# Another order of the input projection's blocks: four delta-rule blocks ahead of three RWKV blocks, with the engines' orders redrawn

### Which function is being tuned?

```python
y = _rmsnorm(x, norm_mix) @ w_in                    # 2048 -> 4112 (delta rule) + 3360 (RWKV)
o_gdn = _gdn_group(y[..., :GDN_COLS], ...)           # needs Q, K, V, Z of a head
o_rwkv = _rwkv_group(y[..., GDN_COLS:], ...)         # needs R, K, V of a pair
x = x + concat(o_gdn, o_rwkv) @ w_out
x = x + cross_attention(rmsnorm(x), rmsnorm(mem), wq, wk, wv) @ wo
x = x + mlp(rmsnorm(x))
# ... then second_block(x, w_in_2, w_out_2, ...)
```

### What was edited?

Before, `w_in` is streamed as the low-rank block, three RWKV blocks (R, K, V of pairs 0 to 3), four delta-rule blocks (Q, K, V, Z of heads 0 to 3), four for heads 4 to 7, three RWKV blocks for pairs 4 to 7. After, heads 0 to 3 come ahead of pairs 0 to 3; the second eight blocks stay. The strings of the four engines for this stage are redrawn. The steps themselves, their number (675 `b`, 210 `g`, 240 `r` on TensorE) and everything behind this stage stay the same. On TensorE the count of groups of neighbouring `b` goes from 274 to 252, and the string ends with 13 steps of `r` in a row where it ended with `5br14b`.

```diff
-IN_ORDER = (("rw", 0), ("rw", 2), ("rw", 4), ("gdn", 0), ("gdn", 2), ("gdn", 4), ("gdn", 6),
+IN_ORDER = (("gdn", 0), ("gdn", 2), ("gdn", 4), ("gdn", 6), ("rw", 0), ("rw", 2), ("rw", 4),
             ("gdn", 1), ("gdn", 3), ("gdn", 5), ("gdn", 7), ("rw", 1), ("rw", 3), ("rw", 5))
...
         "tensor": (
-            "28bg9bg9b2r88br6br3br2br2br5brbrbr2br3br6brbr3brbr2brbrb2rbr2br2brbr3brbr3br5b2r24br2b2r25br9br4br4b"
...
-            "brbrb2rbrbrbrbrbrbrbrb2r5br14b"
+            "28bg9bg9b2r122bgb2g7b2g2bg2bgbgbgbg2bgbgbgbgbgbgbgbgbgbg2b2gbgbg6bg57brb3g3br2br3brbgrg3brgbrbrgbr"
...
+            "rgbrgbr2grbrgbrgbrb2rbg6br2b2r3br3br2br2brbr3brbrbrbr2brbrbrbrbrbrb13r"
         ),
         "scalar": (
...
-            "s3ko"
...
+            "4rs3gsg3rgsrgsrgsrkgs3krgsrsgrs2g2rsr2gs2gsgsrks3kr3s3rsr2s4rsks3k2r2sorsrsorsrsorskrs3k5ro"
         ),
         "vector": (
...
-            "6rgs6rgs2rgsg2rg2rsgsrsrsrsrsr2s2rs2rs2rs4rs2rs3rsrso2so2so2so"
...
+            "s3rs6rs5rs3r2s4rsosrsorsrsorsrs16ro"
         ),
```

More of the change, by code:

```diff
@@ L190 @@
-            "rgbrgb2rbr2brbgbr2bgr2gbrbrbr2b2r2g2bg3bgbrgbg2rgbg5brgbg2bg2brbgbrbgbgbrgbr5brg3brg2brgbr2gbrgbrgbr"
-            "2brg2brbgr2grb2r2brbr2gbrbrg2brbrgbrgbg2rgbgbg2bgbrbg2r2bg3bgbrg2bg2brbgbgbrgb2gbrgbr4bgbr2brbrgbrbr"
-            "bgr2gr2brbrbgrgbrg2rbrgbrgbrgbrgbrgbrgbrgb2rgbgbgbrgb2rgbg2bgbrg2b2gbrgbrg2brbr2bgrbrbrbrbrbrbrbr2br"
-            "brbrb2rbrbrbrbrbrbrbrb2r5br14b"
+            "28bg9bg9b2r122bgb2g7b2g2bg2bgbgbgbg2bgbgbgbgbgbgbgbgbgbgbg2b2gbgbg6bg57brb3g3br2br3brbgrg3brgbrbrgbr"
@@ new lines @@
+            "gbrgbrbrgbg2brg2brgbr2br2b2rbr2brgbrgbrgbgrbrgbrgb2rgbgb2gbg2brg2b2r7br24bg4br2bgr2g3br3brbg18bgbgrb"
+            "rg2brgbrgbrgbrgbrgbrgbgr3brgbrgb2rgrbrgbrgbrgbrgbr2gbrgb2rg7bg6br2b2r8brb3g3br2br3brbgrg3brgbrbrgbrg"
+            "brgbrbrgbrgbrgbrgbrgb2rgrbrgbrgbrgbgrbrgbr2b2rgb2gbgbg4br3b2rg7br3b3gbr2br4bgr2brg2brgbrbgrbgbrgrbrg"
+            "brgbrgbrgbrgbrgb2rgbrgbrgbrgbrgbgbr2grbgrb2rg6bg2br2b2r8brb3g3br2brbr2br2g4bgrbrbrgbrgbrgbrbrgbrgbrg"
+            "brgbrgb2rgrbrgbrgbrgbgrbrgbrgb2r2gbgbg4br2b2rbg6br2b3g2br4brbg3brgbr3bgrbrbrgbrg4brgbrbrgbrgbrgbrgbr"
@@ L194 @@
+            "gb2rgrbrgbrgbrgbgrbrgbrgb2r2gbgbg4br2b2rg8brb3gbr3brgbgbrgrg2brgbrgbrgbrgbrgbrgbgbrgbrbrgbrgbrgb2rgb"
+            "rgbrgbr2grbrgbrgbrb2rbg6br2b2r3br3br2br2brbr3brbrbrbr2brbrbrbrbrbrb13r"
         ),
         "scalar": (
-            "3sk2sk3s2k2gsrsgr5sksk7sksk7sksks3rsrs4r2s3r2srkryskyrys2ysyrysyrs3rsr2sksk2ysr2ysys2ysysr2sksk2ysys"
-            "y3r2sysyrysyskrysk2y2rs2yrgysygryg2rsgrsr5gsr2gsrgr2gsrgk2r2gryskygygysgysygysyg2s3gsrgs3gkgrsk2ysys"
-            "ygygsys2ysgsg3rsgrkskygys2ys2gysygygsy2g2rsg2rsgsr2grkrsky2gysy3gs2yr2yrsy2grsgrgrsgrg3rs3gs2gkrgskr"
@@ L199 @@
-            "g2sgs3r2gsrs5gs4rsgkgs3k3rsg2rgsrgrsgr2grsg2rgr2gsgsgsr2gkrs2kg2k2g3kgk3rgkr2k2g4rgsg3rsgrsrgr2gsrgs"
-            "r2grgs2rgrsgk2gs3ksr5grs3gs4rsgs4rgsg2rsrkgs3krgsr2grgsgrgsr2grgs3r4gsgs2grgrsgks3kg3rsrgs4r2gs3g2rs"
-            "rgsg2rsr2grgsrk3grgs3k3rgsgsgsgsrgrsgs2g3rsrkgs3kgs4r2g2s2rgsrsrsrsrks3krsrs2rsr3srsrks3k2so2so2sosk"
-            "s3ko"
+            "3sk2sk3s2k2gsrsgr5sksk2ysys2ysysysy2sksk2ysys2ysysysy2sksk2ysys2ysysysy2skysk3ysygs2ygsy2g2s5gs2gsgk"
+            "gsk2gs3gs3gsg4sksk7sksks3rsrgsg4rg2s3r4gsrgrgrgsrkgyskyrygysr2ys2ryrygs3gsr2grgsgsg3rsrksk2ysys2ysys"
@@ L203 @@
+            "ysys4rgs2gksk2ryrs2y3gs2ysysysy2grsr2grsgrkyg2yrsk2yg2yrsyg3r2gs4gsrgsr3srk2rskrgsg4rg2s3r4gsrgrgrgs"
+            "rgrsgrg3rsgk2gs3kgrgsr3g2srs3rs3gs4rsgk2g3rs2kg2krgkr2kgkgkrkrgkrgrgs2rgr2gs3gsgrgr3s3rsrkgs3k4r2gs3"
+            "rs5gs2rgrgsrgrsgrg3rs3gs2gkr2grs3kg2s4rs3gs4rs3gs3r2gsrkrgs3krgsrgrsgrg3rs3gs2gr2grsg2srk2rs3krgs2gs"
+            "4rs3gsg3rgsrgsrgsrkgs3krgsrsgrs2g2rsr2gs2gsgsrks3kr3s3rsr2s4rsks3k2r2sorsrsorsrsorskrs3k5ro"
         ),
         "vector": (
-            "8skg2rsrgsrgrg22srsrs6rs5rs5rs4rsrsyr2ys2ysyrysyrsrsrs2rs2rsrysyrysyrysyrysys2rs2rs2rsy2rsyrysyrsy2s"
@@ L206 @@
[L206 to L210, removed]
@@ L211 @@
-            "6rgs6rgs2rgsg2rg2rsgsrsrsrsrsr2s2rs2rs2rs4rs2rs3rsrso2so2so2so"
+            "8skg2rsrgsrgrg5sys2ys2ysysysy3sys2ys2ysysysy3sys2ys2ysysysy3sysysysys2gs2gs4gsgs2gs2gsgs3gs2g13srsr2"
+            "gs6rs7rg2rs2r2gsg4rs4g2rsgyrygysyrysyrysyg2rgsrg3rgs5rg2rsrgrg3rsrgsysyrysyrysysysyrgsrgrg3rs5rs4r2g"
+            "ysygyrsyrysysysyrgsr4gsrgrsgrygysrygyrsg2rgrs2rgrsrgrg2r2gs2rs2rs4rsr2gs6rs7rg2rs2r2gsg4rs4g2rsgrgrs"
+            "grgrsrgrg2rs5rgsrgrgrgsrg2rs3rgsg3rs10r2gs2rgrsrg3rsr2k4g2kr2kgr2krgrgrgsg2rgs2rg2rsrgrg2rg2rgs2rs4r"
@@ L212 @@
+            "sr2gs6rs11r2gs2g3rsrgs3g2rsgrgrsgrgrsrgrg2rs2rg4rgrgsrg2rsrg2rsr2g2rs8rgrgs2rgs2rg2rs4rgs3grsrsgrgrs"
+            "grgrsrgrg2rs2rg4rgrgsrgrgs4rsr2gs5rs5rgrgs2rgrsrg2rs4g4rsgsrgsrgsrsgrsgrsgs2rgrs2rsr4gs4rs2rsrs5rsrg"
+            "s3rs6rs5rs3r2s4rsosrsorsrsorsrs16ro"
         ),
         "gpsimd": (
-            "12rgrg2r2grgr7gr3g3r3grgrgrgrgrgr3grg2r2g2rgrg2r3grgrg2r3g5r4gr2gr2g6rgr6grg4rg2rgrgr5g4rg6r"
+            "8grg2rg2rgrgrgr2grg3r2grgrgrgrgr2g2rg2rg2rgrgrgr2grgr2g3rgrg2rgr3g4r2grg2rgrgr2grgr2g3rg2rgrgr2grgr2"
@@ L215 @@
+            "g2rgrgrgrgrgrg10r"
         ),
```

### What did one profiled run look like?

One profiled execution on the slowest core, in us unless ns is written; L12 is line 12 of the kernel. 1 busy time (PEld: TensorE's weight loads), 2 busy tenths in 40 slices (PEclk: granted clock), 3 DMA queues, 4 the chain that ended last, 5 costly groups with the idle time before them and its releaser, 6 DMA issues.

```text
span 2376.4 us, 42745 instructions
## 1 busy us (share of the span) xinstructions
PE 2338.5 (98%) x18613; PEld 2104.9 (89%) x18613; DVE 1373.3 (58%) x1986; ACT 1064.9 (45%) x1648; POOL 159.6 (7%) x199
## 2 busy tenths in 40 slices
PE   7999999999999999999999999999999999999998
PEld 7999999988887788998998998998997999989986
DVE  5478675665566455445545445445455556657676
ACT  5445444444443344344443443443444445445452
POOL 0010212211221000000010000000000000000000
PEclk9999999999999999999999999999999999999999
DMA  6545444524443486435655555565555555565653
GB/s 243 179 146 183 141 148 158 169 92 133 140 134 121 146 282 204 158 125 189 220 184 193 191 189 192 187 194 192 183 194 177 186 183 189 179 201 174 181 181 124
DMA packets 233399, 414.78 MB, mean 175 GB/s; under 512 B 28449, under 2 KB 49588, under 8 KB 232052
## 3 DMA queue, kind: packets, MB, share of 16 engines
q1 hardware_dynamic: 213900, 385.39, 50.6%
q10 hardware_dynamic: 19312, 26.65, 3.3%
HBM read 401.43 MB, written 18.44 MB: 177 GB/s over the span
## 4 chain that ended last, share of the span: by engine, by line
PE 95%; DVE 3%; ACT 1%; issue 1%; DMA 0%; POOL 0%; SPq 0%; ACTq 0%; DVEq 0%; POOLq 0%
PE bank L734 48%; PE bank L737 32%; PE bank L1578 1%; PE bank L1588 1%; PE bank L1585 1%; PE bank L2014 1%; DVE weights_rest L695 1%; PE bank L2030 1%; ACT weights_head L688 1%; PE bank L1905 1%; PE bank L2022 1%; PE bank L1921 1%; PE bank L1289 1%; PE bank L1283 1%; PE bank L1561 1%
## 5 line engine op out<-in xcount | busy, mean ns | idle before, releaser
L695 DVE TENSOR_TENSOR weights_rest<-weights_raw,weights_head 128x1024 fp32r<-128x1024 f32 (+1 forms) x696 | 848.3, 1225 | 694.5 <-ACT weights_head L688 693.6
L688 ACT ACTIVATE weights_head<-weights_raw 128x1024 fp32r<-128x1024 f32 (+1 forms) x696 | 735.2, 1057 | 1017.7 <-PE bank L734 541.7
L734 PE MATMUL bank<-operand_head,weights_head 128*128 128x256 f32 x1968 | 578.5, 294 | 4.1 <-DVE weights_rest L695 2.2
L734 PE MATMUL bank<-operand_head,weights_rest 128*128 128x256 f32 x1968 | 548.8, 279 | 0.0
L734 PE MATMUL bank<-operand_rest,weights_head 128*128 128x256 f32 x1968 | 548.7, 279 | 0.0
L734 PEld LDWEIGHTS bank<-operand_head,weights_head 128*128 128x128 f32 x1968 | 369.2, 188 | 26.0 <-issue 10.7
L734 PEld LDWEIGHTS bank<-operand_rest,weights_head 128*128 128x128 f32 x1968 | 369.7, 188 | 0.5
L734 PEld LDWEIGHTS bank<-operand_head,weights_rest 128*128 128x128 f32 x1968 | 369.5, 188 | 0.0
L734 PE MATMUL bank<-second_operand_head,weights_head 128*128 128x256 f32 x1280 | 359.7, 281 | 0.0
L734 PE MATMUL bank<-second_operand_rest,weights_head 128*128 128x256 f32 x1280 | 357.5, 279 | 0.0
L734 PE MATMUL bank<-second_operand_head,weights_rest 128*128 128x256 f32 x1280 | 357.1, 279 | 0.0
(11 more groups left out here) (393 smaller groups left out, 2351.2 us busy)
## 6 DMA issues: line engine op xcount, KB each, us to landing
weights_raw<-in_w_in_dram SPq DMA_DIRECT2D x120, 1024.0 KB, 5.2
weights_raw<-in_mlp_w_up_dram SPq DMA_DIRECT2D x64, 1024.0 KB, 5.1
weights_raw<-in_mlp_w_down_dram SPq DMA_DIRECT2D x64, 1024.0 KB, 5.0
weights_raw<-in_w_out_dram SPq DMA_DIRECT2D x32, 1024.0 KB, 5.1
weights_raw<-in_xattn_wk_dram SPq DMA_DIRECT2D x16, 1024.0 KB, 6.2
weights_raw<-in_xattn_wv_dram SPq DMA_DIRECT2D x16, 1024.0 KB, 5.5
weights_raw<-in_xattn_wq_dram SPq DMA_DIRECT2D x16, 1024.0 KB, 5.0
weights_raw<-in_xattn_wo_dram SPq DMA_DIRECT2D x16, 1024.0 KB, 5.0
```

The costliest lines, as they stand in the source:

```text
L688: self.act.activation(head, raw, ACT.Copy).then_inc(self.head_made, 1)
L695: self.dve.tensor_tensor(rest, raw, head.bitcast(F32), ALU.subtract).then_inc(self.rest_made, 1)
L734: m = pe.matmul(bank[:, o:o + T], w[:, k, c * P:(c + 1) * P], x[:, kt, :], **kw)
```

### How fast was the old version?

| | us |
|---|---|
| median of 3 runs | 2378.31 |
| the profiled execution's own time | 2377.69 |
| its span | 2376.4 |
| PE busy | 2338.5 (98%) |
| DVE busy | 1373.3 (58%) |
| ACT busy | 1064.9 (45%) |
| POOL busy | 159.6 (7%) |

### What happened to the run time?

| | before | after |
|---|---|---|
| median, us (7 runs each, same chip) | 2378.63 | 2387.30 |
| range, us | 2377.71 to 2381.32 | 2387.00 to 2388.76 |
| span of the profiled execution | 2376.4 | 2385.8 |
| mean granted clock | 0.998 | 0.994 |

A forecast was written before the change was run, and what follows sets the result against it. The prediction took TensorE to bound the kernel where the change acts. It summed 2378.3 - 4.6 (turns) + 9.2 (bare tail) = 2382.9 us, and said 2382.5 as some old waits may go, range 2373 to 2391.

The forecast's parts named there:

- the norm ahead of the last transpose: Near the end of pair 7: eight short steps of 0.2 to 0.4 us and their handovers, estimated at 4.2 us.
- the direction: Whole kernel: slower by over 0.2% had chance 0.45, within 0.2% 0.34, faster by over 0.2% 0.21.
- the idle time of the tail: Last 13 steps of pair 7, now bare: TensorE sits through the other engines' replies, adding 9.2 us.
- the three chunks: Pair 7's last steps: VectorE steps between each chunk's products leave TensorE about 1.15 us idle, 3.5 us in all.
- the rest where it said 1.5: Pair 7's last steps: the four copies and sums around the chunks cost about 1.5 us.
- nothing is added behind the tail: Projection after pair 7: it has enough K tiles that don't need pair 7, so 0 us is added.
- the interior: TensorE's string ahead of the tail: equally dense as before, its waits staying at a few us.
- the saving on turns: TensorE turning between stream and small steps: 22 fewer turns at 0.21 us each, saving 4.6 us.
- The other side: Whole kernel: bare tail costs only 4 us, most of 8 us interior waits vanish, about 2372 us; faster had chance 0.21.

### Why the prediction came out as it did

**The main cause.** The change is slower by 8.7 us mainly because TensorE's string now ends with 13 dependent steps of the last RWKV pair in a row, with no piece of the weight stream between them. In the changed kernel TensorE waits 9.04 us in ten holes there (4.29 us of it for the norm ahead of the last transpose) and falls to the half clock. With the same 13 steps made bare in the old order of the blocks, by the ends of the strings alone, the kernel took 2390.91 us against 2378.19 us. With those steps covered by eight pieces of the next projection, and the wait that this brought at a PSUM bank removed, the changed kernel took 2376.14 us against 2387.30 us: with its end covered, the new order as a whole is no slower than the old one, though it idles 4.7 us more ahead of the tail.

**Right: the direction and the idle time of the tail.** The prediction put 9.2 us on the replies of the other engines, from VectorE steps of 0.29 and 0.35 us and the norm; the trace after has 9.04 us, 4.29 us for the norm where 4.2 us was estimated, 3 x 1.15 us for the three chunks as predicted (0.77 and 0.38 us each), and 1.3 us for the rest where it said 1.5. The time lay in the range of 2373 to 2391 us, but 4.8 us over the predicted 2382.5 us. Two terms were missing and one was too small, and that they cancelled in part was luck.

**Left out: the clock.** Nothing in the sum said that an idle TensorE also gets slower. The granted clock was 0.50 from 835 us to nearly 852 us. By the starts and durations this costs some 2.6 us within the tail (the steps of pair 7 that run at 0.69 us in place of 0.43 us and so on) and 1.9 us in the first pieces of the projection behind it, where matmuls start 0.43 us apart and not 0.23 us: 4.5 us together. The statement that nothing is added behind the tail was wrong by those 1.9 us. With useless matmuls in the holes, 35 in all, the clock stayed at 1.00 in the tail and the kernel took 2383.76 us, 3.5 us less.

**Wrong: the interior.** The prediction took the rest of the two strings to be equally dense and expected the waits between 50 us and the tail to stay at a few us. They grew from 6.4 to 11.1 us (50 to 828.4 us); of the 11.1 us, 7.4 us are three kinds of steps of pairs that wait for VectorE. The strings show less room, which fits these waits, though no run tests it alone: after its low-rank steps pair 0 goes on 262 pieces into the stream, and not 134, because its R, K and V blocks now come after the four of the delta rule, so the eight pairs share the last 413 of 675 pieces where they had 541. The heads gain no room for it. Head 0's result overwrites a K row that pair 0 must have read first (the delta rule's "out" step waits for pair 0's "shift1"). In the changed kernel TensorE's last step of head 0 is at 188.21 us, but VectorE writes its result only at 227.61 us, right behind pair 0's shifts:

```profile
225.81 0.48 DVE L1189 SCALAR_TENSOR_TENSOR rw_rkv_tanh_or_inverse<-rwkv_rkv,rw_columns,rw_rkv_tanh_or_inverse 128x255 f32<-128x255 f32 x1
...
227.61 0.48 DVE L1473 SCALAR_TENSOR_TENSOR rwkv_rkv<-bank,gdn_half_norm,gdn_head_qkvz 128x256 f32<-128x256 f32 x1
```

So "heads first" is really head 0 first and the rest tied to the pairs, with 57 pieces of bare stream before pair 0. That this crowding is why the string had to end bare fits the counts and this row; a version with the heads' results in a place of their own wasn't tried.

**Undersized: the saving on turns.** The prediction priced a turn of TensorE from the weight stream to a small step and back at 0.21 us and allowed 22 fewer of them, 4.6 us. The traces give more. The projection by `w_out` begins at 840.10 us before and at 847.73 us after, 7.6 us later; idle time in the tail (9.0), clock in the tail (2.6) and idle time in the interior (4.7) are 16.3 us, so some 8.7 us were saved. TensorE's busy time over the whole kernel says the same: it fell by 4.4 us although the half clock put some 4.5 us on it, so the same instructions took 8.9 us less. That all of it comes from turns isn't shown. Beyond the 4.6 us, part lies on the side of the small steps: in the changed kernel a group of sixteen 64-column matmuls holds TensorE mostly for 0.47 or 0.52 us when another small step follows and for 0.56 or 0.61 us when a piece does. By that 22 turns give some 2 us, and the rest, again some 2 us, is not settled.

Put together: 9.0 (idle in the tail) + 4.5 (clock) + 4.7 (interior) - 8.7 (saved) - 0.4 (a short stop at 841.90 us that only the kernel before has) = 9.1 us, against 9.4 us between the two spans. Since the 8.7 us were found by subtraction, only what comes behind the start of the projection tests this sum: 1.9 - 0.4 = 1.5 us there, against 9.4 - 7.6 = 1.8 us. The prediction had 9.2 - 4.6 = 4.6 us more, which it rounded down to 4.2; the missing clock and interior, 9.2 us together, stand against 4.1 us of saving that it didn't count.

**The other side.** The way to a faster kernel was a tail of only 4 us and interior waits that vanish, 2372 us. Neither happened. The changed kernel with its tail covered and the new bank wait removed, 2376.14 us, is faster than the old one by 0.13%, its interior waits still at 11.1 us.

### What carries over to other kernels?

Where a serial chain is hidden in a stream, look at where the chain ends relative to the stream: the last steps without cover cost the sum of the other engines' replies, and here the clock as well (9.0 and 4.5 us). Cover can be borrowed from the next stage, but then look at what that stage's first result waits for: here eight borrowed pieces opened a new hole of 3.4 us at a PSUM bank. And before a producer is moved ahead, check whether its results share memory with something that must be read first.

### What did the runs show of the hardware?

- TensorE went to half clock with holes that were each short. In the changed kernel it was busy for 4.13 of the 6.60 us from 828.4 us, the longest single hole was 0.77 us, and from 835 us the clock was 0.50. It came back shortly before 852 us, after the stream had begun again at 847.7 us. With the bare tail in the old order of the blocks it came back to 1.00 once between 824 and 828 us, while TensorE stood in the 4.30 us wait for the norm (busy for 0.53 of these 4 us, mean clock 0.93), and was at 0.50 again from 828 to 832 us. In the kernel with the covered tail, busy for 19.63 of 21.60 us, it stayed at 1.00.
- The Trainium skill, TensorE: Matmul & The Clock Gate, in "HAM oscillation — how this bites in real kernels", describes waits between bursts of matmuls after which the next burst starts at half rate. The trace agrees roughly for the one hole of 3.4 us in the kernel with the tail covered but the bank wait left: the stream went on at 864.08 us at the full clock, and from about 865.1 us to 868.4 us its starts were 0.43 us apart. The section speaks of long gaps; here the clock also fell among holes of at most 0.77 us.
- The Trainium skill, TensorE: Matmul & The Clock Gate, in "Wait — 56ns, not 53.3ns?", gives starts 426.7 ns apart for 512 columns at the lower clock and 215.7 ns at the full one. The trace has 0.43 us, as the page says, and 0.23 us, a little more than it says.
- Useless matmuls, 35 of 0.226 us, in the holes of a chain made the kernel 3.5 us faster: the clock stayed at 1.00 where it had been 0.65 (828.4 to 850 us). With 62 of them it was 1.3 us slower than with none, as the projection then began 3.4 us later.
